# A decoder layer on eight cores: last down projection whole and last in the stream, busy matmuls before the second FFN

## Chip, cores and metric

One Trainium2 chip, all 8 NeuronCores. Each core computes 128 of the 1024 rows of the sequence, and the 128 rows ahead of them (the halo) as far as the attention window and the convolution need them; every core reads all weights from HBM. The cores exchange nothing. The metric is the device time of one execution in microseconds, that of the slowest core.

## The reference

```python
cond = silu(c)
mod = cond @ w_ada + b_ada              # 9 groups of 1024: shift, scale, gate for three stages
h = x * (1 + sc1) + sh1                                     # first block
x = LN1(ALPHA * x + 0.5 * (1 + g1) * swiglu(h, w1_gate_up, w1_down))
h = x * (1 + sc2) + sh2                                     # mixer
q, k, v, u, b_gate, c_gate = split(h @ w_in)
attn = sliding_window_attention(rope(q), rope(k), v, sinks) # window 128, 8 heads, 2 k/v heads
conv = b_gate * causal_conv3(c_gate * u)
x = LN2(ALPHA * x + (1 + g2) * (concat(attn, conv) @ w_out))
h = x * (1 + sc3) + sh3                                     # second block
x = LN3(ALPHA * x + 0.5 * (1 + g3) * swiglu(h, w2_gate_up, w2_down))
```

x is 1024 x 1024 f32; swiglu has an inner width of 2816: `(silu(g) * u) @ w_down` with `g, u = split(h @ w_gate_up)`.

## The kernel before

**The stream.** All weights come as one stream of 230 items of 128 x 1024 f32 (512 KB), numbered here from 0 in the order of `STREAM`. SyncE issues their DMAs in that order into 16 raw slots (`load`, L495). `raw_slots` gives each item the slot that is due free first, by the order `MIXER_ENDS` for the items of the mixer, and an item is issued when the one before it in its slot has been released: by the split (pieces of the two FFN blocks), by a sum (units of w_ada) or by TensorE (weights of the mixer, read as they are).

**Pieces and units.** The inner width of each FFN block is cut into 11 chunks of 256. A chunk has four gate-up pieces and two down pieces. Their products are made from split operands: ScalarE writes a rounded high part `w_hi` (`hi`, L925), VectorE the rest `w_lo` (`lo`, L1190), and TensorE adds three fast products (`three`, L517 to L519). There are 12 slots of split pieces. A unit of w_ada (72 of them) is multiplied by the condition and summed on VectorE (`sum_unit`, L1196). Mixer weights and activations are multiplied unsplit, as f32, and leave two records per matmul in the trace (`direct`, L532; L776; `project`, L874).

**Order.** Every engine has its order written out by hand; waits are on semaphores. In the first block both tiles (own, halo) go through all chunks. Its last chunk's gate-up pieces are items 106, 107, 109 and 111, its down pieces 113 and 115, with units between; two of these (112 and 114) are the first of the late units `LATE`, the scale and shift of the third stage. Then come q, k/v, b, u and c weights (116 to 146), the eight output weights (147 to 150, 156 to 159) and, from 160 on, second-block pieces; the first four of those, `SECOND[0:4]`, are items 127, 128, 134, 135. `SECOND[4:8]`, the gate-up pieces of chunk 1, are items 160 to 163. The stream ends with the gate-up pieces of chunk 10 (214 to 217), the down pieces of chunk 9 (218, 219), gate units (220, 221), the down pieces of chunk 10 (222, 223), and six gate units (224 to 229).

**Between mixer and second block.** VectorE gates the convolution (L1573), sums five late units, makes the columns of stage 3 (`affine_cols`), splits `SECOND[4:8]`, and only then takes norm 2: `ln_sums` waits for the first half of the projection, then for the whole (`s_dhalf`, `s_out`). `late_scale` gets a root from ScalarE. Rows 0 to 511 of the columns are normalised by VectorE, the rest by ScalarE (`late_h_rows`), TensorE transposes them (`turn_late`, L558), both engines modulate and split them (`late_h_hi`, `late_h_lo`), and the gate-up matmuls of chunk 0 begin.

**End.** Per chunk TensorE does gate-up (24 matmuls), a transpose of the product of the chunk before, and that chunk's down (12 matmuls). The last down goes by halves of the output; `ln_sums` for norm 3 starts on the first half, with the gate rows that `turn_gate` and `gate_copy` make from all eight gate units' sums. Two stores end the kernel.

## Time and profile before

| | |
|---|---|
| median of 2 runs | 402.8 us (402.35 to 403.25) |
| profiled execution | 404.28 us |
| its span, slowest core (7) | 402.5 us |
| spans of cores 0 to 6 | 400.8, 399.5, 397.1, 399.8, 399.2, 399.1, 399.5 us |
| PE, DVE, ACT busy | 362.9, 331.4, 195.3 us |
| raw weights read | 230 items of 512 KB |

The span is from the first to the last instruction of a core. Where no core is named, rows are of core 7. PE is TensorE, DVE VectorE, ACT ScalarE, SP SyncE. A matmul's row has a duration longer than its step, as matmuls are pipelined; the distance of two starts is the step.

### The profile page before, as it was taken

What the parts mean: (1) busy time and instruction counts of PE and PEld (TensorE: products, weight loads), DVE (VectorE), ACT (ScalarE), POOL (GpSimd) and SP (SyncE); (2) the same over time, 40 slices, a digit from 0 to 9 for tenths busy, and PEclk for the clock granted to TensorE, in tenths of its full rate; (3) what the DMA queues carried; (4) which work ended last, traced back from release to release, by engine and by line L of the source; (5) the groups of instructions that cost most, each with busy time, mean ns of one, the idle gap of its engine ahead of it and who ended that gap; (6) DMA issues with size and microseconds to landing.
All of it is one profiled execution on the core that took longest, in us unless ns stands there. A gap on an engine that the chain in (4) does not pass through costs nothing.

```text
span 402.5 us, 4779 instructions; the slowest of 8 cores (397.1 to 402.5 us)
## 1 busy us (share of the span) xinstructions
PE 362.9 (90%) x1632; PEld 282.9 (70%) x1632; DVE 331.4 (82%) x560; ACT 195.3 (49%) x290; POOL 0.2 (0%) x4
## 2 busy tenths in 40 slices
PE   4289979999999999998899999999599999999891
PEld 2278757778888888886688576884276888888670
DVE  0799887689789998988577967978889999999777
ACT  2435437554444455444314263433498677877330
POOL 0000000000000000000000000000000000000000
PEclk9779998999999999999899999999889999999997
DMA  7999999999999999999999997999999999999911
GB/s 204 330 343 332 308 318 344 329 339 301 330 335 336 307 319 324 337 325 333 314 344 302 294 304 226 321 318 311 340 321 337 337 313 327 302 343 335 325 42 52
DMA packets 34322, 122.80 MB, mean 305 GB/s; under 512 B 3949, under 2 KB 4333, under 8 KB 34298
## 3 DMA queue, kind: packets, MB, share of 16 engines
q1 hardware_dynamic: 33866, 122.36, 93.6%
q8 instruction: 13, 0.21, 0.2%
q10 hardware_dynamic: 432, 0.14, 0.2%
q14 instruction: 11, 0.09, 0.1%
HBM read 121.96 MB, written 0.52 MB: 304 GB/s over the span
## 4 chain that ended last, share of the span: by engine, by line
PE 48%; DMA 27%; DVE 17%; ACT 3%; issue 2%; SPq 2%; DVEq 0%; ACTq 0%
DMA raw<-weights_dram 27%; PE banks L517 12%; PE banks L519 11%; PE banks L518 11%; DVE w_lo L1190 6%; PE banks L532 5%; DVE raw L1196 4%; PE banks L776 4%; ACT w_hi L925 3%; SPq L495 2%; PE banks L599 1%; DVE banks L1292 1%; DVE x_own L1293 1%; DVE a_lo L1283 1%; DVE prod L1279 1%
## 5 line engine op out<-in xcount | busy, mean ns | idle before, releaser
L1190 DVE TENSOR_TENSOR w_lo<-raw,w_hi 128x1024 fp32r<-128x1024 f32 x132 | 157.0, 1222 | 23.3 <-ACT w_hi L925 22.4
L925 ACT ACTIVATE w_hi<-raw 128x1024 fp32r<-128x1024 f32 x132 | 134.7, 1055 | 55.7 <-DMA raw<-weights_dram 48.8
L517 PE MATMUL banks<-w_hi,h_hi_lo 128*128 128x512 f32 x264 | 107.8, 408 | 16.3 <-DVE w_lo L1190 15.9
L519 PE MATMUL banks<-w_hi,h_hi_lo 128*128 128x512 f32 x264 | 104.8, 397 | 0.0
L518 PE MATMUL banks<-w_lo,h_hi_lo 128*128 128x512 f32 x264 | 104.5, 396 | 0.0
L1196 DVE SCALAR_TENSOR_TENSOR raw<-raw,cond_row 128x1024 f32<-128x1024 f32 x72 | 86.7, 1220 | 12.5 <-DMA raw<-weights_dram 12.0
L517 PEld LDWEIGHTS banks<-w_hi,h_hi_lo 128*128 128x128 f32 x264 | 50.9, 193 | 29.0 <-issue 14.9
L519 PEld LDWEIGHTS banks<-w_hi,h_hi_lo 128*128 128x128 f32 x264 | 50.6, 192 | 11.2
L518 PEld LDWEIGHTS banks<-w_lo,h_hi_lo 128*128 128x128 f32 x264 | 51.0, 193 | 9.9
L517 PE MATMUL banks<-w_hi,a_hi 128*128 128x512 f32 x132 | 54.1, 410 | 2.8 <-DVE a_lo L1283 2.0
L519 PE MATMUL banks<-w_hi,a_lo 128*128 128x512 f32 x132 | 52.0, 394 | 0.0
L518 PE MATMUL banks<-w_lo,a_hi 128*128 128x512 f32 x132 | 52.0, 394 | 0.0
L931 ACT ACTIVATE sg<-banks 128x256 f32<-128x256 f32 x33 | 12.7, 384 | 44.6 <-PE banks L519 44.5
L517 PEld LDWEIGHTS banks<-w_hi,a_hi 128*128 128x128 f32 x132 | 25.2, 191 | 8.8 <-DVE a_lo L1283 2.9
L519 PEld LDWEIGHTS banks<-w_hi,a_lo 128*128 128x128 f32 x132 | 25.1, 190 | 5.6
L518 PEld LDWEIGHTS banks<-w_lo,a_hi 128*128 128x128 f32 x132 | 25.3, 191 | 5.0 <-issue 0.2
L937 ACT ACTIVATE a_hi<-banks 128x256 fp32r<-128x256 f32 x33 | 12.6, 382 | 27.4 <-PE banks L599 21.8
L1279 DVE TENSOR_TENSOR prod<-sg,banks 128x256 f32<-128x256 f32 x33 | 13.7, 417 | 11.9 <-ACT sg L931 9.7
L1283 DVE TENSOR_TENSOR a_lo<-banks,a_hi 128x256 fp32r<-128x256 f32 x33 | 13.9, 421 | 5.5 <-ACT a_hi L937 5.1
L532 PE MATMUL banks<-raw,h_own 128*128 128x512 f32 (+1 forms) x48 | 18.1, 523 | 0.0
L943 ACT ACTIVATE h_hi_lo<-gate_row,affine 128x256 fp32r<-128x256 f32 x8 | 4.8, 601 | 24.8 <-DVE affine L1215 24.8
L776 PE MATMUL banks<-h_own,raw 128*128 128x130 f32 x128 | 15.4, 278 | 0.0
(155 smaller groups left out, 237.7 us busy)
## 6 DMA issues: line engine op xcount, KB each, us to landing
raw<-weights_dram SPq DMA_DIRECT2D x230, 512.0 KB, 18.7
x_own<-x_dram SPq DMA_DIRECT2D x1, 512.0 KB, 5.8
x_halo<-x_dram SPq DMA_DIRECT2D x1, 512.0 KB, 7.5
out_dram<-x_own SPq DMA_DIRECT2D x2, 256.0 KB, 2.1
mask<-mask_dram SPq DMA_DIRECT2D x1, 128.0 KB, 17.8
cols<-cols_dram ACTq DMA_DIRECT2D x1, 70.5 KB, 6.3
ident<-ident_dram ACTq DMA_DIRECT2D x1, 64.0 KB, 2.0
gate_row<-rows_dram SPq DMA_DIRECT2D x1, 48.0 KB
```

The source lines that it names most:

```text
L517: pe.matmul(ps, st_hi, mv_hi, start=first, stop=False)
L518: pe.matmul(ps, st_hi, mv_lo, start=False, stop=False)
L519: return pe.matmul(ps, st_lo, mv_hi, start=False, stop=last)
L532: return pe.matmul(ps, mixer_h(tile, k), w_raw, start=k == 0, stop=k == KT - 1)
L776: mm = pe.matmul(bank[6 + i % 2][:, 2 * P * m:2 * P * m + P + 2], w_raw[:, k % 4, at], h_own[:, k, :], start=k == 0, stop=k == KT - 1)
L925: act.activation(w_hi[:, i % SPLIT_SLOTS, :], raw_place(n), ACT.Copy).then_inc(s_hi, 1)
L931: act.activation(sg[:, p % 2, :], gu_bank(p)[:, 0:CHUNK], ACT.Silu).then_inc(s_sg, 1)
L937: act.activation(a_hi[:, p % 2], prodT_bank(p), ACT.Copy).then_inc(s_ahi, 1)
L1190: dve.tensor_tensor(w_lo[:, s, :], raw_place(n), w_hi[:, s, :].bitcast(F32), ALU.subtract).then_inc(s_lo, 1)
L1196: dve.scalar_tensor_tensor(raw_place(n), raw_place(n), 1.0, cond_row[:], ALU.mult, ALU.mult, accum_out=sums[:, u:u + 1]).then_inc(s_unit, 1)
L1279: dve.tensor_tensor(prod[:, p % 2, :], sg[:, p % 2, :], gu_bank(p)[:, CHUNK:], ALU.mult).then_inc(s_prod, 1)
L1283: dve.tensor_tensor(a_lo[:, p % 2], prodT_bank(p), a_hi[:, p % 2].bitcast(F32), ALU.subtract).then_inc(s_alo, 1)
```

## The change

- The last down (chunk 10 of the second block) is not split. Its two weight items are laid out by halves of the output, item 228 for columns 0 to 511 and 229 for the rest, and stand last in the stream, behind all eight gate units (220 to 227). ScalarE copies the transposed product to `last_act`; `last_down` does two f32 matmuls for each half.
- Behind the projection TensorE does `BUSY` = 13 matmuls of 256 columns on split piece `SECOND[0]`, whose result nobody reads (`keep_busy`).
- The second half of the projection is cut into two of 256 columns, in banks of their own; `ln_sums` for norm 2 takes three parts, with statistics of 256 columns. The first three of the eight output weights are used for all parts, then the other five part by part; the gating of the convolution gives way by halves.
- The first block's last chunk has its gate-up pieces as items 106 to 109 and its down pieces as 111 and 113; the two late units are items 114 and 115, summed just before and just behind the sums of norm 1.
- In the mixer, `MIXER_ENDS` has another order: C1.1 and the first output weight take the slots of the k/v pieces, the next two those of units 140 and 141. ScalarE splits `SECOND[2:4]` right after the first k/v copy, ahead of the halo's modulation and the gate copies. VectorE sums units 140 and 141 after the rope of the halo. TensorE does the fourth convolution input and the turn of b ahead of values and probabilities.
- In the second block VectorE makes the low part of the first activation ahead of chunk 0's fourth piece, one residual row per chunk, and the gate sums in groups of 4, 2 and 2.
- ScalarE fetches the Silu table right after the root of norm 2; the bias column of the norm is made after the first normalised part.
- Three small constant tensors come in one DMA; the condition is spread by a column of ones that VectorE sets.

```diff
-END_UNITS = EARLY_UNITS[LEAD + IN_LOOP * (LAG0 - FIRST):] + LATE[:2]
+END_UNITS = EARLY_UNITS[LEAD + IN_LOOP * (LAG0 - FIRST):]
+BUSY = 13
...
-MIXER_ENDS = [*LATE[2:7], *SECOND[:2], *Q, LATE[7], *SECOND[2:4], *LATE[8:10], *KV, LATE[10], *B, *UC[0], *UC[1],
+MIXER_ENDS = [*LATE[:7], *SECOND[:2], *Q, LATE[7], *SECOND[2:4], *KV, *LATE[8:11], *B, *UC[0], *UC[1],
...
-    out += with_units(FC - 1, END_UNITS) + MIXER
+    g, d = gate_pieces(FC - 1), down_pieces(FC - 1)
+    out += [END_UNITS[0], *g, END_UNITS[1], d[0], END_UNITS[2], d[1]] + MIXER
     for c in range(FC - 1):
-        out += second_pieces(c) + (GATE2[:2] if c == FC - 3 else [])
-    out += GATE2[2:]
+        out += second_pieces(c)
+    out += GATE2 + LAST_DOWN
...
+            def last_down(p):
+                pe.wait_ge(s_alast, 1)
+                for i in range(2):
+                    wait_loaded(pe, LAST_DOWN[i])
+                    for f in range(FT):
+                        mm = pe.matmul(down_banks(p)[i], last_act[:, f, :],
+                                       raw_place(LAST_DOWN[i])[:, HALF * f:HALF * (f + 1)], start=False, stop=f == FT - 1)
+                    mm.then_inc(s_down if i else s_dhalf, 1)
...
+            def keep_busy():
+                pe.wait_ge(s_rowuse, 4)
+                wait_lo(pe, SECOND[0])
+                hi, lo = w(SECOND[0], HALF)
+                for i in range(BUSY):
+                    pe.matmul(gu_bank(G2), hi[:, 0, 0:P], hi[:, 1], start=True, stop=True)
...
+            conv_inputs(3)
+            turn_b()
             values(0)
+            turn_probs(2)
             values(1)
-            conv_inputs(3)
-            turn_probs(2)
             turn_probs(3)
-            turn_b()
...
-            for k in OUT_ORDER[:-3]:
+            for k in OUT_ORDER[:3]:
+                pe.wait_ge(s_cprod, (k - PAIRS) // 2 + 1)
+                project(k, 0)
+                project(k, 1)
+                project(k, 2).then_inc(s_part, 1)
+            for k in OUT_ORDER[3:]:
...
-            for k in OUT_ORDER[-3:]:
-                project(k, 1).then_inc(s_out if k == OUT_ORDER[-1] else s_part, 1)
+            for k in OUT_ORDER[3:]:
+                mm = project(k, 1)
+            mm.then_inc(s_quarter, 1)
+            for k in OUT_ORDER[3:]:
+                project(k, 2).then_inc(s_out if k == OUT_ORDER[-1] else s_part, 1)
+            keep_busy()
...
             copy_kv(OWN)
+            hi(SECOND[2])
+            hi(SECOND[3])
+            modulate((1, HALO, 0))
+            modulate((1, HALO, 1))
             gate_copy(1, 0)
             gate_copy(1, 1)
-            modulate((1, HALO, 0))
-            modulate((1, HALO, 1))
-            hi(SECOND[2])
-            hi(SECOND[3])
...
-            sum_units(LATE[8:10])
             rope_k(HALO)
             residual(1, 0)
-            sum_units(LATE[10:11])
+            sum_units(LATE[8:11])
...
+                parts = [(0, HALF, s_dhalf, li + 1), (HALF, D, whole, count)]
+                if li == 2:
+                    parts[1:] = (HALF, HALF + CHUNK, s_quarter, 1), (HALF + CHUNK, D, whole, count)
...
-                if c:
+                if c > 1:
                     act_lo(p - 1)
-                else:
+                elif c == 0:
                     lo(SECOND[10])
                     lo(SECOND[11])
-                if 0 < c < FC - 1:
+                if c == FC - 1:
+                    sum_units(GATE2[4:6])
+                elif c:
+                    for m in n[:2]:
+                        lo(m)
+                product(p)
+                if c == 0:
                     lo(n[0])
                     lo(n[1])
-                elif c:
-                    sum_units(GATE2[5:7])
-                product(p)
...
+                    lo(n[2])
+                    act_lo(p)
+                    lo(n[3])
...
                 if c == FC - 2:
-                    sum_units(GATE2[2:5])
+                    sum_units(GATE2[:4])
...
-            sum_units(GATE2[7:])
+            sum_units(GATE2[6:])
             gate_columns(2)
-            act_lo(G2 + FC - 1)
```

## Rows read from the trace of the kernel before

**Rows 1.** Page, part 2: DMA engines, busy tenths in 40 slices

```profile
DMA  7999999999999999999999997999999999999911
```

**Rows 2.** Busy us by stretch: PE, PEld, DVE, ACT, POOL, clock, DMA share, GB/s

```profile
240.00:250.00 10.00, 9.98 (x43) 6.23 (x42) 7.72 (x15) 4.21 (x8) 0.00 (x0) 1.00 0.74 219
```

**Rows 3.** Chain that ended last: start us, us, what

```profile
272.59 8.97 DMA raw<-weights_dram
...
307.08 0.50 PE banks L517
...
359.04 19.48 DMA raw<-weights_dram
```

**Rows 4.** Timeline of ACT: start us, us, what, [idle before <-releaser]

```profile
192.36 1.06 ACT L925 ACTIVATE w_hi<-raw 128x1024 fp32r<-128x1024 f32 x1 [2.40 <-DMA raw<-weights_dram]
...
281.59 1.06 ACT L925 ACTIVATE w_hi<-raw 128x1024 fp32r<-128x1024 f32 x1 [0.21 <-DMA raw<-weights_dram]
...
378.55 1.06 ACT L925 ACTIVATE w_hi<-raw 128x1024 fp32r<-128x1024 f32 x1 [0.74 <-DMA raw<-weights_dram]
```

**Rows 5.** Timeline of PE, end of the first block

```profile
191.27 0.50 PE L517 MATMUL banks<-w_hi,h_hi_lo 128*128 128x512 f32 x1 [1.63 <-DVE w_lo L1190]
...
194.73 0.50 PE L517 MATMUL banks<-w_hi,h_hi_lo 128*128 128x512 f32 x1 [1.80 <-DVE w_lo L1190]
...
197.06 0.63 PE L518 MATMUL banks<-w_lo,a_hi 128*128 128x512 f32 x1
...
197.49 0.63 PE L519 MATMUL banks<-w_hi,a_lo 128*128 128x512 f32 x1
```

**Rows 6.** Timeline of PE, second block

```profile
307.08 0.50 PE L517 MATMUL banks<-w_hi,a_hi 128*128 128x512 f32 x1 [0.80 <-DVE a_lo L1283]
...
376.65 0.50 PE L517 MATMUL banks<-w_hi,a_hi 128*128 128x512 f32 x1 [1.21 <-DVE a_lo L1283]
...
379.55 0.39 PE L517 MATMUL banks<-w_hi,h_hi_lo 128*128 128x512 f32 x1
...
387.64 0.44 PE L599 MATMUL banks<-ident,prod 128*128 128x128 f32 x2 [0.87 <-DVE prod L1279]
```

**Rows 7.** Timeline of DVE, mixer

```profile
240.09 2.36 DVE L1190 TENSOR_TENSOR w_lo<-raw,w_hi 128x1024 fp32r<-128x1024 f32 x2 [2.95 <-ACT w_hi L925]
```

**Rows 8.** Timeline of PE, projection to second block

```profile
271.52 7.11 PE L874 MATMUL banks<-raw,sg 128*128 128x512 f32 x16 [0.51 <-issue]
...
290.03 1.97 PE L558 MATMUL banks<-ident,x_own 128*128 128x128 f32 x8 [4.54 <-DVE x_own L1257]
...
292.43 0.76 PE L517 MATMUL banks<-w_hi,h_hi_lo 128*128 128x512 f32 x1 [0.42 <-DVE h_hi_lo L1273]
```

**Rows 9.** DVE: norm 2 in the timeline; products (page, part 5)

```profile
283.82 0.69 DVE L1292 TENSOR_TENSOR banks<-banks,gate_row 128x512 f32<-128x512 f32 x1
...
288.04 0.21 DVE L1316 BATCH_NORM_AGGREGATE ln_s<-ln_s 128x2 f32<-128x12 f32 x1
...
L1279 DVE TENSOR_TENSOR prod<-sg,banks 128x256 f32<-128x256 f32 x33 | 13.7, 417 | 11.9 <-ACT sg L931 9.7
```

**Rows 10.** Timeline of ACT, first Silu of the second block

```profile
297.40 1.28 ACT L931 ACT_TABLE_LOAD   x1
```

**Rows 11.** Core 0: timelines of ACT and PE

```profile
191.88 1.06 ACT L925 ACTIVATE w_hi<-raw 128x1024 fp32r<-128x1024 f32 x1 [2.84 <-DMA raw<-weights_dram]
...
291.38 0.77 PE L517 MATMUL banks<-w_hi,h_hi_lo 128*128 128x512 f32 x1 [0.90 <-DVE h_hi_lo L1273]
...
376.03 0.50 PE L517 MATMUL banks<-w_hi,a_hi 128*128 128x512 f32 x1 [0.28 <-DVE a_lo L1283]
```

**Rows 12.** Core 0: busy time by stretches

```profile
290.00:294.00 4.00, 3.10 (x10) 2.35 (x9) 3.77 (x11) 3.90 (x8) 0.00 (x0) 0.53 1.01 341
...
294.00:298.00 4.00, 4.00 (x12) 3.08 (x11) 4.00 (x4) 3.51 (x4) 0.00 (x0) 0.61 1.02 337
```

**Rows 13.** Timeline of DVE, norm 3, second half

```profile
393.93 0.68 DVE L1292 TENSOR_TENSOR banks<-banks,gate_row 128x512 f32<-128x512 f32 x1
```

More of the change, by code:

```diff
@@ L135, in ffn2_order @@
         out += gate_pieces(c, 1) + down_pieces(c - 1, 1)
-    return out + down_pieces(FC - 1, 1)
+    return out
 SECOND = ffn2_order()
+LAST_DOWN = down_pieces(FC - 1, 1)
 def between():
@@ L614, in down @@
                         for f in range(FT):
-                            n = down_piece(c, f, second)
+                            n = down_piece(c, f)
                             hi, lo = w(n, D)
@@ L910, in _ @@
             turn_gate(2, 1)
-            down(p)
+            last_down(p)
             spread_row(bank[0], 4, 0)
@@ L1149, in _ @@
                 hi(n)
-            warm_table(ACT.Sqrt)
+            fetch_table(ACT.Sqrt, 0)
             root(2)
+            fetch_table(ACT.Silu, 1)
             late_h_rows()
@@ L1283, in act_lo, with ln_sums @@
                 dve.tensor_tensor(a_lo[:, p % 2], prodT_bank(p), a_hi[:, p % 2].bitcast(F32), ALU.subtract).then_inc(s_alo, 1)
[L1285 to L1295 removed]
+            def ln_sums(li, stage, tile, places, whole, count):
+                s = ln_s[:, li, STATS:]
+                parts = [(0, HALF, s_dhalf, li + 1), (HALF, D, whole, count)]
+                if li == 2:
+                    parts[1:] = (HALF, HALF + CHUNK, s_quarter, 1), (HALF + CHUNK, D, whole, count)
+                for ps, (first, last, done, n) in zip(places, parts):
+                    at = slice(first, last)
+                    dve.wait_ge(s_gate, 2 * stage + 1 + first // HALF)
+                    dve.wait_ge(done, n)
+                    step(dve.tensor_tensor(ps, ps, gate_row[:, stage, at], ALU.mult))
+                    step(dve.scalar_tensor_tensor(x[tile][:, at], x[tile][:, at], ALPHA, ps, ALU.mult, ALU.add))
+                    wide = CHUNK if li == 2 else HALF
+                    for a in range(first, last, wide):
+                        i = a // wide
+                        step(dve.bn_stats(s[:, 6 * i:6 * i + 6], x[tile][:, a:a + wide]), a + wide == D)
             def ln_scale(li):
                 s = ln_s[:, li, :]
[L1300 removed]
+                step(dve.bn_aggr(s[:, 12:14], s[:, STATS:STATS + 12]))
                 mean, var, v, r, t, y = (s[:, i:i + 1] for i in (12, 13, 14, 17, 20, 21))
@@ L1572, in _ @@
             dve.wait_ge(s_bT, 1)
-            dve.tensor_tensor(conv, conv, quarters(6), ALU.mult).then_inc(s_cprod, 1)
+            for i in range(2):
+                at = slice(2 * i, 2 * i + 2)
+                dve.tensor_tensor(conv[:, at], conv[:, at], quarters(6)[:, at], ALU.mult).then_inc(s_cprod, 1)
             sum_units(LATE[11:])
@@ L1657, in weight_items @@
     mixer.append(pieces(np.concatenate([w_out[h] for h in heads] + [w_out[ATTN_W:]], 0), 1))
+    last = slice(CHUNK * (FC - 1), CHUNK * FC)
+    second = ffn(w2, d2)
+    second[-1] = d2[last].reshape(FT, P, 2, HALF).transpose(2, 1, 0, 3).reshape(FT, P, PIECE)
     ada = [w_ada.T.reshape(N_UNITS, P, D)]
-    return np.concatenate(ffn(w1, d1) + mixer + ffn(w2, d2) + ada, 0)[STREAM]
+    return np.concatenate(ffn(w1, d1) + mixer + second + ada, 0)[STREAM]
 def kernel(x, c, positions, w_ada, b_ada, ffn1_w_gate_up, ffn1_w_down, ln1_g, ln1_b, w_in, conv_w, attn_sinks, w_out,
```

119 lines of the change are left out of this document (55 added, 64 removed).

## Prediction

> **What bounds the kernel now.** I read the slices of the page first: the DMA line stands at 9 from the second slice to the last two [rows 1], so the 230 items of 512 KB are one stream that hardly ever pauses. It does in two places: the stretch from 240 to 250 us has the DMA engines 0.74 busy [rows 2], and in the last two slices (10 us each) the stream has run out while work goes on. Then the chain of waits: it runs through the stream until item 111 lands, through TensorE up to the end of the mixer, through the stream again until item 163 lands (8.97 us from 272.59), through TensorE from 307 us on, and once more through the stream from 359.04 to 378.5 [rows 3]. So three things take turns, the stream, TensorE and, in the two places where a layer norm stands alone, VectorE. The change must be followed from one hand-over to the next; a gain in one stage counts only up to the next one that the stream gates.
>
> The pace of the stream comes from its landings, as ScalarE sees them [rows 4]: item 163 at 281.59 and item 223 at 378.55, thus 60 items in 96.96 us, 1.616 us each. From item 111 (192.36) to item 163 it was 89.23 us for 52 items, 1.716 each: 5.2 us were lost, most of it in the pause at 240 to 250 us.
>
> **First part: order at the end of block 1.** The two stalls of TensorE before 191.27 and 194.73 (1.63 and 1.80 us by the row's own count) wait for the splits of the last two gate-up pieces of chunk 10; the matmuls right behind stand 0.43 us apart at half clock [rows 5] where they stand 0.24 apart at full clock (12 from 376.65 to 379.55 [rows 6]). These pieces were items 109 and 111 and become 108 and 109, one and two landings earlier, so at about 187.3 and 188.9; with 1.06 us on ScalarE and 1.2 us on VectorE the splits end at 189.6 and 191.2, when TensorE would want them (189.5 and 191.1). Both stalls go, 3.4 to 3.7 us, and with them the slow stretch behind: eight matmuls at 0.43 for 0.24, 1.5 us. The pieces of the last first-block down move up by two places too and are covered. TensorE reaches the mixer about 5 us earlier on this core, 3 to 3.5 on cores whose clock did not fall. The two late units that leave this region are summed around the norm, 1.2 us each, beside TensorE's own work; their slots are those of two B pieces, whose matmuls come after the transposes of the halo. I cost this at nothing; if VectorE had no room there, it would be 1.2 us each.
>
> **Second part: slots in the mixer.** I wrote out which item takes over which slot. The pause at 240 to 250 comes from items 144 and 145, which wait until the second-block pieces 2 and 3 are split: VectorE idles 2.95 us for ScalarE ahead of 240.09 [rows 7], because ScalarE copies gates and modulates the halo first. The change splits them right after the first k/v copy, some 3 us earlier, on top of the 5; the two output weights behind move to slots freed by the k/v pieces. All of these are then issued before their predecessor in the stream lands, so I take the whole pause as gone. The cost is that the halo's modulation comes 2 us later; the k/v matmuls of the halo start 1 to 2 us after it, which covers it. Bounds: nothing of the 5.2 us comes back, or all. I take all, since the queue then holds several items throughout. Item 163 lands at 192.36 + 52 x 1.616 = 276.4 instead of 281.59.
>
> **Third part: projection, norm 2 and busy matmuls.** The projection is 16 matmuls of 512 columns, 13.9 us, in two rows like the one shown (16 records in 7 us, two records for a matmul, so 0.87 us each) [rows 8]. Cutting the second half into two of 256 columns leaves that sum. TensorE starts it at about 266.2 (the 5 us, and 0.3 from the order of the transposes), so the first half is there at 275.8. But the norm stands on VectorE behind the split of item 163: 276.4 + 2.2 = 278.6, later than the first half. So the norm is gated by the stream and not by TensorE, and a finer cut only costs. Two parts of 512 take 4.22 us from 283.82 to 288.04 [rows 9]. Ops of 256 columns take 0.42 us for 0.69 [rows 9], so each 256 part is about 1.35 us and the first half with two statistics 2.25: 4.95 us, 0.73 more. The Trainium skill, page "VectorE: DVE Perf Modes", section on the TRN2 errata, says that each instruction pays a fixed extra latency and advises tiles of 512 elements or more. The trace agrees (0.42 is more than half of 0.69), and by that rule the cut is a loss wherever VectorE is the one that is late.
>
> The busy matmuls: 13 of 256 columns. None of this kind and width stands in the trace; bounds are 0.12 us each (half of 0.24) and 0.22 (half of 0.43), so 1.5 to 2.8 us; I take 1.5, they start at full clock. They run from about 280.2 to 281.7, with nothing waiting behind them, as the next transposes wait for the norm until about 285.4. They cost nothing. Do they keep the clock? Before, TensorE idles 4.54 us ahead of 290.03, and the first matmuls of block 2 stand at 0.43 [rows 8]. In the new order idleness is 285.4 - 281.7 = 3.7 us, and from the end of solid work to the first block-2 matmul it is 287.8 - 281.7 = 6.1 us, against 6.9 before. That is too alike to bank on; I take the clock as before. The Silu table (1.28 us) moves from ahead of the first Silu, where it was covered [rows 10], to behind the root; it ends about when ScalarE's share of the norm is due: 0 to 0.4 us, I take 0. The scale for ScalarE made one op later gives VectorE 0.13.
>
> Block 2 starts at 276.4 + (292.43 - 281.59) + 0.73 - 0.13 = 287.8, 4.6 us earlier. On core 0, second slowest at 400.8, item 111 landed at 191.88 and block 2 began at 291.38 [rows 11]: 191.88 + 84.0 + 11.44 = 287.3, 4.1 earlier.
>
> **Fourth part: block 2 and its end.** The stall of 0.80 ahead of 307.08 goes, as the low part is made before the fourth piece and the residual. The one of 1.21 ahead of 376.65 goes, as gate sums leave its way (0.28 on core 0 [rows 11]), and the 0.87 ahead of 387.64 goes, as Silu and product of chunk 10 no longer stand behind two splits and the sums [rows 6]. Core 0 has only the 0.28. Unsplitting the last down takes 2 splits from ScalarE (2.1 us) and 2 from VectorE (2.4), both off the path now. On TensorE it is a loss: a half was 6 matmuls at 0.24, 1.4 us, and becomes 2 of 0.87 [rows 8], so the first half comes 0.3 later; the second half is covered by VectorE's three ops of 0.7 on the first, 2.1 us. The gate columns need all eight sums; the last gate unit is now item 227, landing at 276.4 + 64 x 1.616 = 379.8; two sums stand behind chunk 10's product (380.0), so columns are ready at 382.7 where TensorE wants them at 382: 0.7 more. Together +1.0. The last item, 229, lands at about 383, before TensorE asks for it (384.5). The tail from VectorE's second half to the end, 402.5 - 393.93 = 8.6 us [rows 13], is untouched.
>
> **Sum.** Core 7: -4.6 - 0.8 - 1.2 - 0.9 + 1.0 = -6.5, a span of 396.0. Core 0: -4.1 - 0.3 + 1.0 = -3.4, 397.4, now the slowest. The profiled execution took 404.28 for its span of 402.5, so 1.8 around it: 399.2. The median was 402.8, 1.5 below the profiled one; the same 5.1 off gives **397.7**, 1.3% faster. A measurement of this kernel tells about 2% from no change.
>
> **Rivals.** (A, 0.45) As above, 395.5 to 400.5 by the bounds of the pause and of single waits.
> (B, 0.20) The busy matmuls hold the clock. Core 0 runs at 0.53 of the clock from 290 to 294 us and 0.61 from 294 to 298 [rows 12]: 6.9 us at half clock, 5.7 of them in block 2, 2.8 us lost, so 394.9. For it: both slow stretches of core 7 stand behind idle TensorE. Against: an idle gap of nearly 4 us remains. The Trainium skill, page "TensorE: Matmul & The Clock Gate", section "HAM oscillation", has waits for DMA bring the clock to half and asks for uninterrupted work; by it the filler helps the more, the less of a gap follows it, which is rather the next rival's case than mine.
> (C, 0.12) The norm is not gated by item 163, because the stream gains more once the queue is full. Then the thirds do their work: last quarter at 280.2, norm sums done at 281.6 instead of 283.6, the gap after the busy matmuls 1.7 us, clock held: 397.7 - 2.0 - 2.8 = 392.9.
> (D, 0.17) The time earned on TensorE is waited away and item 163 lands as before, as it did with less of a pause on other cores. Left are 0.3 to 2 us in block 2 against 0.7 and 1.0: 402.5.
> (E, 0.06) **Slower.** The stream's end is exposed. Before, the last six items were only gate units; now the last down waits for item 229. It decides from a landing later than 391.8 (393.93 less 1.8 of matmuls and 0.3). Were the pace of items 111 to 163 with their pause, 1.716, that of all the rest, it would land at 192.4 + 118 x 1.716 = 394.9, VectorE's second half would start at 396.7 and the time be 405.1. Against it speaks that block 2 kept 1.616 for 60 items in a row.
>
> The likeliest is A. The range takes in B, most of C and D: 393.2 to 402.3. Faster by over 2% means below 394.7: C, a bit under half of B, a little of A, 0.24. Slower by over 2%, above 410.9: 0.02.
>
> **What would show it.** No idle TensorE over 0.5 us between 186 and 200 us and the clock at 1.00; DMA above 0.95 from 240 to 250; item 163's high part at 276 to 277; the first half of the norm starting behind the split of that item and not behind a matmul; block 2 from 287 to 288 with 0.43 us steps; last-down halves 1.7 us apart. The prediction is wrong if the pause stays, if the clock is full at the start of block 2, or if TensorE waits for item 229.

## The result, and the profile after

The changed kernel takes 399.2 us (median of 11 runs, nine of them from 398.05 to 399.96), the kernel before 403.36 us beside it on the same chip (10 runs). The ratio is 0.9891, 95% interval [0.9869, 0.9912]: 1.1% faster, within the 2% that count as no change here. The forecast was 397.7.

Four chips took part. I call them A (the two kernels alone), B, C and D (the three groups of experiments). In some executions all cores of a die run at 0.81 to 0.95 of TensorE's clock, whatever the kernel (on chip C in every run of the kernel before), so what is compared below is the **mean core**: the mean span of all core executions with a clock of 0.96 or more, with its standard error (cores taken as independent). No ratio to the kernel before is given on chip C.

The page of the profiled execution (399.29 us) first; it is that of the slowest core, 1:

```profile
span 397.5 us, 4831 instructions; the slowest of 8 cores (393.2 to 397.5 us)
...
PEclk9779989999999999999999999999999999999996
DMA  7999999999999999999999999999999999999911
```

The stream now ends two slices before the end as before [rows 1]. On core 7 the pause at 240 to 250 us is gone, 0.98 busy for 0.74 [rows 2] (columns as there: PE, PEld, DVE, ACT, POOL, clock, DMA share, GB/s):

```profile
240.00:250.00 10.00, 10.00 (x59) 6.64 (x58) 9.06 (x21) 4.72 (x15) 0.00 (x0) 1.00 0.98 330
```

The turn from the mixer to block 2, core 7, timeline of TensorE (start, us, engine, line, operation, idle time before it). It answers to [rows 8]:

```profile
266.83 6.29 PE L911 MATMUL banks<-raw,sg 128*128 128x512 f32 x20
...
280.52 3.34 PE L854 MATMUL banks<-w_hi 128*128 128x512 f32 x13
285.14 1.63 PE L574 MATMUL banks<-consts,x_own 128*128 128x128 f32 x8 [1.28 <-DVE x_own L1299]
287.28 0.47 PE L533 MATMUL banks<-w_hi,h_hi_lo 128*128 128x512 f32 x1 [0.51 <-DVE h_hi_lo L1318]
287.59 0.39 PE L534 MATMUL banks<-w_lo,h_hi_lo 128*128 128x512 f32 x1
287.82 0.40 PE L535 MATMUL banks<-w_hi,h_hi_lo 128*128 128x512 f32 x1
```

Two things are to be seen. The thirteen unread matmuls have **512 columns**, not 256, and take 3.34 us; and the first matmuls of block 2 follow each other in 0.23 us, the full clock, where they stood 0.43 apart before. This holds on cores 1, 2 and 7 of chip A; on core 0 the step grows to 0.43 after two faster ones, and on the other four it is 0.43 from the start.

ScalarE and VectorE of the same core ([rows 4, 9] before): item 163 lands at 276.25, its split ends as the norm's first half begins.

```profile
276.25 1.06 ACT L968 ACTIVATE w_hi<-raw 128x1024 fp32r<-128x1024 f32 x1 [0.65 <-DMA raw<-weights_dram]
```
```profile
277.34 1.23 DVE L1233 TENSOR_TENSOR w_lo<-raw,w_hi 128x1024 fp32r<-128x1024 f32 x1 [0.48 <-ACT w_hi L968]
278.48 0.69 DVE L1340 TENSOR_TENSOR banks<-banks,gate_row 128x512 f32<-128x512 f32 x1
...
283.22 0.26 DVE L1366 BATCH_NORM_AGGREGATE ln_s<-ln_s 128x2 f32<-128x24 f32 x1
```

Block 1's end ([rows 5] before) and block 2 ([rows 6]) on TensorE of core 7:

```profile
187.20 0.47 PE L533 MATMUL banks<-w_hi,h_hi_lo 128*128 128x512 f32 x1 [0.75 <-DVE w_lo L1233]
...
360.79 0.50 PE L533 MATMUL banks<-w_hi,a_hi 128*128 128x512 f32 x1 [1.33 <-DVE a_lo L1328]
...
370.25 0.50 PE L533 MATMUL banks<-w_hi,a_hi 128*128 128x512 f32 x1 [0.73 <-DVE a_lo L1328]
...
382.74 1.06 PE L583 MATMUL banks<-consts,gate_col 128*128 128x128 f32 x8 [0.74 <-DVE gate_col L1279]
383.64 3.60 PE L660 MATMUL banks<-raw,gate_row 128*128 128x512 f32 x8
```

The two stalls at 191 and 195 are gone and one of 0.75 is left. The waits at 307, 376 and 387 are gone too, but two others stand at 360 and 370. There TensorE wants the activation of chunk 7 or 8, whose low part is queued on VectorE behind the split of the second down piece of the chunk that follows (items 213 and 219). On core 1, the slowest, such a wait lies on the chain that ended last: a transfer of 20.04 us from 348.71, the split, the activation, for which TensorE waits 1.27 us. The cores that held the clock wait most there: 1.27, 1.25 and 2.06 us on cores 1, 2 and 7, 0.45 on core 4, nothing on the other four.

Where the time went is seen best with the starts of four events, averaged over the eight cores of each profiled execution: the first matmul of q, the first of the projection, the first of block 2, and VectorE's last pair of operations. The column "24" is the time of the first 24 matmuls of block 2, "stalls" TensorE's idle time from 185 to 205 us.

| kernel, chip | stalls | q | projection | block 2 | 24 | last pair |
|---|---|---|---|---|---|---|
| before, A | 3.05 | 219.95 | 269.96 | 290.50 | 7.34 | 395.72 |
| after, A | 0.48 | 216.43 | 266.37 | 287.37 | 6.61 | 391.67 |
| no busy matmuls, B | 0 | 214.08 | 264.00 | 283.91 | 7.39 | 388.19 |
| 256 columns, B | 0 | 214.18 | 264.10 | 283.82 | 6.73 | 387.38 |
| after, C | 0 | 214.08 | 264.01 | 283.70 | 5.84 | 386.35 |
| old block-1 end, C | 1.39 | 215.08 | 265.01 | 284.60 | 5.64 | 387.00 |
| old mixer, C | 0 | 213.98 | 263.82 | 284.01 | 6.43 | 387.20 |
| before with busy, D | 2.99 | 219.10 | 269.11 | 289.50 | 6.38 | 394.32 |
| after, D | 0.16 | 215.87 | 265.80 | 286.61 | 6.46 | 390.30 |

On chip A 3.5 of the 4.05 us are there when q begins. From q to the projection every kernel takes 49.8 to 50.0 us. The first matmuls of q on core 7, before and after (each table row averages eight such cores of one execution):

```profile
221.51 3.60 PE L532 MATMUL banks<-raw,h_own 128*128 128x512 f32 x8
```
```profile
216.90 3.60 PE L548 MATMUL banks<-raw,h_own 128*128 128x512 f32 x8
```

What norm 2 waits for has changed. On core 0 of the kernel before item 163 landed early enough, and the norm waited for the projection:

```profile
277.57 1.06 ACT L925 ACTIVATE w_hi<-raw 128x1024 fp32r<-128x1024 f32 x1 [0.16 <-DMA raw<-weights_dram]
```
```profile
282.52 0.70 DVE L1292 TENSOR_TENSOR banks<-banks,gate_row 128x512 f32<-128x512 f32 x1 [0.38 <-PE banks L874]
```

So it was on cores 0 to 6 (landings from 275.0 to 278.3 us); only on core 7, with its landing at 281.59, did the norm begin behind the split. After the change it begins behind the split on all eight cores of chip A. The landing of item 163 moved from 277.25 to 276.28 us on the mean of the eight, 1.0 us, and by 5.3 on core 7.

### The profile page after: what moved, and what is told of

It is laid out like the page before. It is cut to its first block, busy times and chain, and to the rows that moved or that the text cites. A ratio compares the mean times of both kernels' runs of the same rounds, so it can differ in the third digit from the quotient of the medians.

```text
span 397.5 us, 4831 instructions; the slowest of 8 cores (393.2 to 397.5 us)
## 1 busy us (share of the span) xinstructions
PE 364.7 (92%) x1657; PEld 284.5 (72%) x1657; DVE 329.9 (83%) x563; ACT 193.7 (49%) x289; POOL 0.2 (0%) x4
## 4 chain that ended last, share of the span: by engine, by line
PE 44%; DMA 33%; DVE 13%; SPq 4%; ACT 3%; issue 2%; DVEq 0%; ACTq 0%
DMA raw<-weights_dram 33%; PE banks L533 11%; PE banks L535 10%; PE banks L534 10%; PE banks L548 5%; DVE w_lo L1233 4%; SPq L511 4%; PE banks L803 4%; DVE raw L1239 2%; ACT w_hi L968 2%; PE banks L615 1%; PE banks L588 1%; DVE x_own L1341 1%; DVE banks L1340 1%; DVE prod L1324 1%
## 5 line engine op out<-in xcount | busy, mean ns | idle before, releaser
L1233 DVE TENSOR_TENSOR w_lo<-raw,w_hi 128x1024 fp32r<-128x1024 f32 x130 | 155.4, 1221 | 22.5 <-ACT w_hi L968 21.4
L533 PE MATMUL banks<-w_hi,a_hi 128*128 128x512 f32 x128 | 51.9, 406 | 2.0 <-DVE a_lo L1328 1.3
L535 PE MATMUL banks<-w_hi,a_lo 128*128 128x512 f32 x128 | 50.1, 391 | 0.0
L534 PE MATMUL banks<-w_lo,a_hi 128*128 128x512 f32 x128 | 49.9, 390 | 0.0
L533 PEld LDWEIGHTS banks<-w_hi,a_hi 128*128 128x128 f32 x128 | 24.0, 188 | 8.4 <-DVE a_lo L1328 2.8
L535 PEld LDWEIGHTS banks<-w_hi,a_lo 128*128 128x128 f32 x128 | 24.0, 188 | 5.3
L534 PEld LDWEIGHTS banks<-w_lo,a_hi 128*128 128x128 f32 x128 | 24.1, 188 | 4.8 <-issue 0.2
```

The costliest lines, as they stand in the source:

```text
L533: pe.matmul(ps, st_hi, mv_hi, start=first, stop=False)
L534: pe.matmul(ps, st_hi, mv_lo, start=False, stop=False)
L535: return pe.matmul(ps, st_lo, mv_hi, start=False, stop=last)
L1233: dve.tensor_tensor(w_lo[:, s, :], raw_place(n), w_hi[:, s, :].bitcast(F32), ALU.subtract).then_inc(s_lo, 1)
```

## The experiments

My theory with the comparison of the two traces in hand, S, was that the gain comes from the stream without its pause and from the order around the mixer, and that block 2 is then held by the stream. Its rivals: C, the clock kept by the busy matmuls; E, the new end; T, the thirds (letters of this section, not those of the prediction's rivals). "Old" means: as in the kernel before. Most variants are the changed kernel with one part undone.

**No busy matmuls.**
```
-BUSY = 13
+BUSY = 0
```


> The changed kernel without its thirteen unread matmuls (BUSY = 0); its median is 399.2 us, 0.989 of the kernel before. Theory S (the stream): the gain comes from the transfers without a pause and from the order around the mixer, and the second block is then held by the transfer of the last down piece of chunk 9 (TensorE waited 1.33 and 0.73 us there on core 7 of the changed kernel, 1.27 on core 1), so a slower clock at its start is mostly waited away: 399.2 to 400.2 us, 0.989 to 0.992 of before. Rival C (the clock): the thirteen matmuls took 3.34 us on core 1 and kept its first matmuls of the second block at the full step; without them up to 6.8 us run at half clock as before, and all of it shows: 400.7 to 402.5 us, 0.993 to 0.998. In the trace both expect 4.3 to 5 us of idle TensorE ahead of the transposes and a step of 0.43 us at the start of the second block; they differ in the waits at 360 to 371 us, which S expects gone or smaller.

Measured: 395.61 us, 0.9887 [0.987, 0.9904] of the kernel before on chip B (400.41). Core 3, TensorE:

```profile
280.86 1.53 PE L574 MATMUL banks<-consts,x_own 128*128 128x128 f32 x8 [3.50 <-DVE x_own L1299]
282.97 0.77 PE L533 MATMUL banks<-w_hi,h_hi_lo 128*128 128x512 f32 x1 [0.58 <-DVE h_hi_lo L1318]
283.54 0.63 PE L534 MATMUL banks<-w_lo,h_hi_lo 128*128 128x512 f32 x1
283.96 0.63 PE L535 MATMUL banks<-w_hi,h_hi_lo 128*128 128x512 f32 x1
```

The step is 0.43 at once, and the 24 matmuls take 8.52 us on this core, 7.39 on the mean. By its ratio S was right, but only against another chip's changed kernel. The rows say more: up to the projection this execution and that of the changed kernel on chip C agree to 0.01 us (264.00 and 264.01), behind it the one without busy matmuls loses 0.21 to block 2 and 1.55 in the 24, and ends 1.84 later. The waits at 360 to 371 that S relies on are absent here but for one of 0.47 on one core, and on chip C. So by these rows C holds. That is a comparison across two chips.

**Busy matmuls of 256 columns**, the width that I had assumed.
```
-pe.matmul(gu_bank(G2), hi[:, 0, 0:P], hi[:, 1], start=True, stop=True)
+pe.matmul(gu_bank(G2)[:, 0:256], hi[:, 0, 0:P], hi[:, 1, 0:256], start=True, stop=True)
```


> The same thirteen unread matmuls, but of 256 columns (they read and write the first 256), as the prediction took them; in the changed kernel they have 512. They should take 1.5 to 1.7 us in place of 3.1 to 3.3, and leave 2.7 to 4.5 us idle ahead of the transposes where the changed kernel leaves 0.85 to 2.98. The prediction's own step said that the clock at the start of the second block is then as in the kernel before (first matmul 0.76 us, step 0.43). Theory S: 399.2 to 400.2 us. Rival C: the clock is lost for 1.4 to 2.8 us, 400.5 to 402 us.

Measured: 0.9857 [0.9838, 0.9876] of before; mean core 391.30 +- 0.18 us, with none 392.35 +- 0.15. Core 7:

```profile
278.37 1.89 PE L854 MATMUL banks<-w_hi 128*128 128x256 f32 x13
282.13 2.09 PE L574 MATMUL banks<-consts,x_own 128*128 128x128 f32 x8 [1.87 <-DVE x_own L1299]
284.27 0.77 PE L533 MATMUL banks<-w_hi,h_hi_lo 128*128 128x512 f32 x1
```

The first matmuls are slow here too, as my prediction had it: four to seven of the 24 on each core, with no fill 4 to 14. The 24 take 6.73 us for 7.39. So even the short fill is worth 1.05 us (+- 0.23) on the mean core of the same chip, and "the clock as before" was wrong for either width.

**The second norm in halves.**
```
-out_places = (bank[2], bank[3][:, 0:CHUNK], bank[0][:, 0:CHUNK])
+out_places = (bank[2], bank[3])
...
-mm.then_inc(s_quarter, 1)
```


> The changed kernel with the second norm's sums in halves of 512, as in the kernel before (second half of the projection in one bank, statistics in two groups); TensorE's columns are the same. The prediction put the thirds at 0.73 us of VectorE. In halves, the first half begins behind the split at 278.5 and ends at 280.6 (0.69 + 0.69 + 0.75 by the rows of the changed kernel), the projection is whole at 280.5, and the second half ends at 282.7 instead of 283.2. Theory S: the second block begins 0.5 us earlier and waits for the stream as much longer: 398.7 to 399.2 us. Rival T (the thirds pay, since the last one needs less after the projection's end): 0.3 to 0.8 us slower, 399.5 to 400.0.

Measured: 0.9902 [0.9885, 0.9919] of before; mean core 391.66 +- 0.21. VectorE of core 0 with halves, then of core 7 of the changed kernel on chip C, with thirds:

```profile
275.93 0.69 DVE L1339 BATCH_NORM_STATS2 ln_s<-x_own 128x6 f32<-128x512 f32 x1
278.31 0.70 DVE L1334 TENSOR_TENSOR banks<-banks,gate_row 128x512 f32<-128x512 f32 x1 [1.69 <-PE banks L911]
...
280.49 0.21 DVE L1360 BATCH_NORM_AGGREGATE ln_s<-ln_s 128x2 f32<-128x12 f32 x1
```
```profile
276.69 0.43 DVE L1345 BATCH_NORM_STATS2 ln_s<-x_own 128x6 f32<-128x256 f32 x1
277.86 0.43 DVE L1340 TENSOR_TENSOR banks<-banks,gate_row 128x256 f32<-128x256 f32 x1 [0.74 <-PE banks L911]
...
279.25 0.26 DVE L1366 BATCH_NORM_AGGREGATE ln_s<-ln_s 128x2 f32<-128x24 f32 x1
```

The last part waits for TensorE in both, and behind its last matmul 2.18 us are needed with halves, 1.39 with thirds. From the projection to block 2 it is 20.3 us on cores 0, 1, 6 and 7 with halves, 19.6 on seven cores with thirds: the thirds gain 0.70. T was right, S and my prediction wrong, on chips where the norm's end waits for TensorE. The two profiles are of two chips; no run on chip B has the thirds with 13 matmuls of 512 columns, so the gain is shown as a stretch and not as a time.

**The old end**: last down split and ahead of six gate units, the other two behind chunk 8.
```
-        out += second_pieces(c)
-    out += GATE2 + LAST_DOWN
+        out += second_pieces(c) + (GATE2[:2] if c == FC - 3 else [])
+    out += GATE2[2:]
...
-            last_down(p)
+            down(p)
```


> The changed kernel with the end of the kernel before: the last down pieces split in three and ahead of six of the eight last gate units in the stream, their first two behind chunk 8, the sums of those units where they stood. The prediction gave the new end 1.0 us net of the stalls on core 7 and nothing on core 0. Theory S: 399.2 to 400.2 us, 0.989 to 0.992 of before. Rival E (the end is where the gain comes from): 401.5 us or more, 0.995 or above. In the trace: a wait for the last activation ahead of the last down product is back, and the wait of 0.74 us for the gate columns is gone.

Measured: 397.87 us in the one run of which all cores count, which gives no interval (399.42 to 400.76 before); mean core 392.79 +- 0.30 against 396.22 +- 0.17 before. The four cores of the profile that count (0, 1, 4 and 5) take 105.3 us from the start of block 2 to the last pair (103.1 to 108.0), the changed kernel on chip C 102.65 on the mean. Core 4, TensorE and then VectorE:

```profile
368.04 0.52 PE L531 MATMUL banks<-w_hi,a_hi 128*128 128x512 f32 x1 [2.28 <-DVE a_lo L1315]
```
```profile
365.28 1.22 DVE L1226 SCALAR_TENSOR_TENSOR raw<-raw,cond_row 128x1024 f32<-128x1024 f32 x1
...
366.42 1.22 DVE L1226 SCALAR_TENSOR_TENSOR raw<-raw,cond_row 128x1024 f32<-128x1024 f32 x1
...
367.57 0.42 DVE L1315 TENSOR_TENSOR a_lo<-banks,a_hi 128x256 fp32r<-128x256 f32 x1
```

The activation stands behind two gate sums on VectorE, and TensorE waits 2.28 us; on the mean of the four cores such waits come to 2.5 us. The one run is 0.995 of before (399.78), which is E's size, but the mean core is 0.991 of it, which is S's: the time does not decide between the two, the rows show the wait. The same order cost less in the kernel before: there its waits from 370 us on come to 0.57 us on the mean of eight cores (both counts without waits under 0.3 us). On these traces the old end costs the more, the earlier TensorE reaches it. It is not where the gain of the whole comes from, but without the new end much of that gain would have been waited away.

**The changed kernel again, on chip C.**

> The changed kernel as it is, beside three variants on one chip: 0.989 of the kernel before, as in its first timing (0.9869 to 0.9912). The runs without the thirteen matmuls (0.9887) and with 256 columns (0.9857) were on another chip than the changed kernel's own; should it come out at 0.986 here, the 256 columns gain nothing over it.

Measured: 393.13 us, mean core 390.06 +- 0.15; the kernel before 395.65 +- 0.34 (26 cores): 5.6 us, more than on chip A. TensorE waits 0.44 us ahead of the transposes on seven of eight cores, and all seven hold the full clock.

**The order, without three other parts**: no busy matmuls, halves, old end (the three edits above together). The new start and the new first products of block 2 stay in.

> Of the change only the order of the stream, of block 1's end and of the mixer, with the merged loads of the constants: no thirteen matmuls, the second norm in halves, the end of the kernel before. Theory S (the gain is the stream without a pause and the order): 0.989 to 0.993 of before, most of the whole change. Rival (the gain is the sum of small ones, of which the clock and the end make more than half): 0.994 to 1.0. In the trace S expects item 163 at 275 to 278 us and no pause of the DMAs between 240 and 250.

Only ten cores count. Their mean is 391.8 +- 0.6: 1.7 us behind the changed kernel, 3.9 ahead of the one before. This favours S's size, the order, but ten cores are few. It also shows that the parts don't add up: the three edits undone singly cost about 2.3, 1.6 and 2.7 us against the mean core of chip C (390.06; 0.6 less each, should chip B be as much slower as its kernel before), together 1.7.

**The old end of block 1.**
```
-    out += [END_UNITS[0], *g, END_UNITS[1], d[0], END_UNITS[2], d[1]] + MIXER
+    out += with_units(FC - 1, END_UNITS) + MIXER
```
`END_UNITS` has `LATE[:2]` again, and VectorE sums five units between the last splits.


> The changed kernel with the end of block 1 in its old order (five units among the last pieces in place of three, the two units of the next group not first in the mixer). The prediction gave this order 3.4 to 3.7 us of stalls and 1.5 us of clock on core 7, an arrival of TensorE at the mixer 3 to 5 us earlier, and then said that the transfers, not TensorE, set the end of the mixer. Theory S: the stalls at 191 to 197 are back, TensorE's lag shrinks while it waits for the stream in the mixer, 0 to 1.5 us slower than the changed kernel. Rival (block 1's end is the source): 3 us or more slower.

Measured: mean core 391.47 +- 0.15, 1.4 us slower than the changed kernel. Two stalls are back, on core 7:

```profile
187.33 0.50 PE L532 MATMUL banks<-w_hi,h_hi_lo 128*128 128x512 f32 x1 [0.55 <-DVE w_lo L1232]
189.61 0.50 PE L532 MATMUL banks<-w_hi,h_hi_lo 128*128 128x512 f32 x1 [0.61 <-DVE w_lo L1232]
```

1.39 us of stalls on the mean, q 1.0 later, the projection 1.0 later, block 2 0.9 later. The size is S's, the reason is not: none of it is waited away in the mixer. The transfers do not pause here either: from 240 to 250 us the DMA engines are 0.95 to 1.03 busy on the eight cores.

**The old mixer**: slots, ScalarE's and VectorE's order, values and turns.
```
-MIXER_ENDS = [*LATE[:7], *SECOND[:2], *Q, LATE[7], *SECOND[2:4], *KV, *LATE[8:11], *B, *UC[0], *UC[1],
+MIXER_ENDS = [*LATE[:7], *SECOND[:2], *Q, LATE[7], *SECOND[2:4], *LATE[8:10], *KV, LATE[10], *B, *UC[0], *UC[1],
...
             copy_kv(OWN)
+            gate_copy(1, 0)
+            gate_copy(1, 1)
+            modulate((1, HALO, 0))
+            modulate((1, HALO, 1))
             hi(SECOND[2])
             hi(SECOND[3])
-            modulate((1, HALO, 0))
-            modulate((1, HALO, 1))
-            gate_copy(1, 0)
-            gate_copy(1, 1)
```


> The changed kernel with the mixer's old order: the slots handed on in the old order of release, ScalarE's gate copies ahead of the modulations and splits, VectorE's sums of two late units ahead of the rotation, TensorE's values and turns of probabilities in the old places. Theory S: the pause of the transfers at 240 to 250 us is back, item 163 lands 4 to 5 us later, and the kernel is 3.5 to 5 us slower than the changed one (0.998 to 1.001 of before). Rival: what the transfers lose there is made up by a reserve, 0 to 1 us slower.

Measured: 393.76 us, mean core 390.51 +- 0.20, 0.45 +- 0.25 slower. S fell. The pause does not come back; cores 7 and 1, as windows:

```profile
240.00:250.00 10.00, 10.00 (x74) 7.92 (x73) 7.57 (x21) 4.42 (x13) 0.00 (x0) 1.00 0.98 323
```
```profile
235.00:240.00 5.00, 4.98 (x22) 3.24 (x21) 4.93 (x13) 1.15 (x3) 0.00 (x0) 1.00 0.93 242
240.00:250.00 10.00, 10.00 (x68) 7.41 (x67) 7.45 (x21) 4.69 (x14) 0.00 (x0) 1.00 1.00 339
```

What is lost lies behind the mixer: TensorE is idle for 1.05 to 1.07 us ahead of the transposes for 0.44, and four of eight cores lose the clock, so the 24 take 6.43 us for 5.84.

**The kernel before with the busy matmuls.** The same `keep_busy` behind its projection, nothing else.

> The kernel before with nothing added but the thirteen unread matmuls of 512 columns behind its projection. Theory S (the stream, as first stated): nothing, 0.998 to 1.002 of before. Theory C (now the likelier, from the core-by-core rows): without them the first 24 matmuls of the second block took 7.34 us on the mean of the kernel before and 7.39 in the changed kernel without them, with them 5.84 on an undisturbed chip; so 1.5 to 1.8 us on each core, 0.9955 to 0.9965 of before, and the idle time ahead of the transposes falls from 4.3 to about 1.1 us.

Measured: 402.03 us, 0.9982 [0.9962, 1.0003] of before on chip D; mean core 397.75 +- 0.18 for 398.15 +- 0.13. Core 1, then the window of core 0:

```profile
281.47 3.56 PE L827 MATMUL banks<-w_hi 128*128 128x512 f32 x13
286.31 1.20 PE L559 MATMUL banks<-ident,x_own 128*128 128x128 f32 x8 [1.29 <-DVE x_own L1267]
288.45 0.47 PE L518 MATMUL banks<-w_hi,h_hi_lo 128*128 128x512 f32 x1 [0.94 <-DVE h_hi_lo L1283]
```
```profile
240.00:250.00 10.00, 9.98 (x49) 6.37 (x48) 7.73 (x19) 3.47 (x7) 0.00 (x0) 1.00 0.83 236
```

The clock holds on four of eight cores, and yet the gain is 0.4 +- 0.2 us, which is S's size. The four cores that hold it wait 1.2 us where the others wait 0.8 (at 302 to 306), and all four again near 372 or 383 (0.33 to 1.55), of the others one; in that kernel the next waits are ready to take what the clock gives. The pause of the transfers stands here, with the old order at both places.

**The old start and the old first products** of block 2. The early fetch of the Silu table, the place of the bias column, the new order of the output weights and the gating of the convolution by halves were not undone in any run.
```
-            act.dma_start(consts[:], t["consts"][:, :]).then_inc(s_const, 16)
+            act.dma_start(ident, t["consts"][:, 0:P]).then_inc(s_ident, 16)
+            act.dma_start(cols, t["consts"][:, CONST_COLS:CONST_POS]).then_inc(s_const, 16)
+            act.dma_start(consts[:, CONST_POS:], t["consts"][:, CONST_POS:]).then_inc(s_const, 16)
...
-                if c > 1:
+                if c:
                     act_lo(p - 1)
```


> The changed kernel with the start of the kernel before (three loads of constants, of which TensorE waits for the identity) and with VectorE's old order in the first chunks of the second block. Undoing the other parts one by one gave back 1.4, 0.45 and 1.7 us of the 5.6 by which the mean undisturbed core became faster; these two are the parts left. From rows: the first product of the second block waits 0.80 us again, and the first rows of h on ScalarE come at 14.5 us instead of 13.6 on the mean of eight cores. If that lead is carried to the end, 1.3 to 2.0 us slower than the changed kernel; if the lead at the start is used up by the stream, 0.6 to 1.0.

Measured: mean core 394.50 +- 0.22 against 393.75 +- 0.25 of the changed kernel beside it: 0.75 +- 0.33 us. The wait of 0.8 us at 300 is back on all eight cores, which is the size of the loss. q begins at 216.16 for 215.87, so of the lead at the start 0.3 is left.

**Gate columns between the two halves of the last down**, a step beyond the change.
```
+            last_down(p, 0)
             turn_gate(2, 0)
             turn_gate(2, 1)
-            last_down(p)
+            last_down(p, 1)
```


> A step further: TensorE does the first half of the last down product before it turns the gate columns, and the second half behind them. In the changed kernel it waits 0.74 us for the columns on every core, with the last activation long ready (0.39 us of copying, begun 0.9 us after the turn). Expected: that wait gone, the second half ends 0.7 us earlier, VectorE takes up the third norm 0.5 to 0.7 us earlier, and the kernel is 0.5 to 0.7 us faster than the changed one. Rival: the gate rows, copied later behind the first half, become what the norm waits for, and nothing or less than 0.2 us is gained.

Measured: 396.91, 397.14 and 398.68 us in the runs of which all cores count, the changed kernel 397.22, 397.28 and 398.59; mean core 393.30 +- 0.27 for 393.75 +- 0.25. Core 1:

```profile
381.21 0.40 PE L535 MATMUL banks<-w_hi,a_lo 128*128 128x512 f32 x1
381.44 1.88 PE L659 MATMUL banks<-raw,gate_row 128*128 128x512 f32 x4
383.16 1.04 PE L583 MATMUL banks<-consts,gate_col 128*128 128x128 f32 x8
384.03 1.88 PE L659 MATMUL banks<-raw,gate_row 128*128 128x512 f32 x4
```
```profile
391.22 1.41 DVE L1686 SCALAR_TENSOR_TENSOR x_own<-x_own,ln_s,banks 128x512 f32<-128x512 f32 x2
```

The same two events in the changed kernel on this chip, core 0:

```profile
379.93 0.40 PE L535 MATMUL banks<-w_hi,a_lo 128*128 128x512 f32 x1
```
```profile
390.71 0.75 DVE L1686 SCALAR_TENSOR_TENSOR x_own<-x_own,ln_s,banks 128x512 f32<-128x512 f32 x1
```

The wait is gone on all cores. From the last split matmul to the last pair it is 391.22 - 381.21 = 10.01 us, in the changed kernel 390.71 - 379.93 = 10.78. The step itself gives the 0.7; the runs are too few to show it as time (0.45 +- 0.37).

**The changed kernel on chip D.**

> The changed kernel once more, as the base for the two variants and for the kernel before with busy matmuls on the same chip: 393 to 399 us by the chip's pace, 0.986 to 0.991 of before wherever the cores of both are undisturbed.

Measured: 0.987 [0.9818, 0.9923], mean core 393.75 +- 0.25, 4.4 us below the kernel before.

## Why the prediction was right, and where not

**First part, block 1's end: right.** The stalls went, 3.05 to 0.48 us on the mean of chip A, and q came 4.6 us earlier on core 7 (5 was said) and 3.5 on the mean of all (3 to 3.5), if spread from 0.7 to 5.6. One stall stayed that was said to go, 0.75 us on core 7 and up to 1.41 on core 1. On chip D, q moved by 3.2 us and the stalls by 2.8; on C, where this order alone was undone, by 1.0 and 1.4. By itself it was undone on C only; on A and D its larger size is read from the stalls, 2.6 and 2.8 us. What q gained beyond them on A, 0.9 us, was not split up; the new start may be part of it, worth 0.3 on chip D.

**Second part, slots of the mixer: the event right, its price wrong.** Item 163 landed at 276.25 for 276.4 said, without the pause. But I charged 5.2 us of the stream to the time, and in the kernel before they had cost next to nothing. They belonged to core 7 alone, the core that I read. TensorE is the bound from q to the projection: 221.51 to 271.52 on core 7 before, with the pause, is 50.01 us, and 216.90 to 266.83 after, without, is 49.93. What a late item 163 can hold up is the norm alone. From the projection to block 2 it is 20.38 or 20.39 us on four cores of the kernel before and 20.91 on core 7, so its landing cost 0.5 us there. That does not make the earlier landing worthless: had it stayed at 281.59, block 2 could not have begun before about 292.4 on this core (10.84 us behind it, as before), however early TensorE came, and the 4.6 us would have been waited away. This is an estimate from the rows; no run on chip A has the one without the other. With the old slots alone the pause stays away, with the old end of block 1 alone too (both on chip C); with the old orders at both places it is there (chips A and D). So the slots alone do not make it; that it comes from TensorE and VectorE being late is argued and not shown, as there is no profile of the kernel before at full clock on chip C.

**Third part: one step right, two wrong.** The norm was gated by the split of item 163, as said: it began at 278.48 for 278.6, and block 2 at 287.28 for 287.8 (core 0: 286.82 for 287.3). On six cores of chip A block 2 begins 11.03 us behind that landing, on the other two 11.3. This is where part of the gain of block 1 goes on chip A: the projection is 3.6 us earlier, block 2 3.1. On chip C TensorE's end sets it, as in the prediction's rival C, and the chip then shows what that rival described: thirds that pay and a held clock.
- *The thirds* were a loss of 0.73 in the sum. Where VectorE is late they are a loss, of 0.52: 278.48 to 283.22 is 4.74 us, for 4.22 in halves [rows 9]. Where TensorE is late they gain 0.70. The rule on larger tiles, from the Trainium skill, "VectorE: DVE Perf Modes", section on the TRN2 errata, holds for the sum of the operations (0.42 us for half of what takes 0.69); what counts here is what is left behind the last matmul, 1.39 us for 2.18.
- *The busy matmuls* were mis-sized and misjudged. I took 256 columns and 1.5 us; they are of 512 and take 3.3. Of "the clock as before" the runs showed the contrary: 24 matmuls in 7.34 us before, 6.61 after on chip A, 5.84 on C. By the prediction's own sign a full clock at the start of block 2 speaks against it, and on three cores of chip A the clock is full there. This is its rival B in kind, at 0.7 us on the mean of chip A (1.3 on core 7) for its 2.8. The rule of the Trainium skill, "TensorE: Matmul & The Clock Gate", section "HAM oscillation", that a wait between matmuls brings the clock down and work without one keeps it, fits: the variant without busy matmuls, idle for 3.5 to 4.0 us ahead of the transposes, began block 2 at half clock on all cores; the one with 256 columns, idle for 1.9 to 2.4, too but for less time; of the cores that were idle for 0.44 us none did.

**Fourth part: the sum near, its terms not.** The waits at 307, 376 and 387 went and the gate columns cost the 0.74 that I gave them. But two new waits, 1.33 and 0.73 us on core 7, stand behind the splits of the last down pieces of chunks 8 and 9, which I had not seen: block 2 catches up with the stream on chip A. They take what the clock gave, and stand longest on the cores that held it. From block 2's start to VectorE's second half core 7 took 101.50 us before [rows 6, 13] (393.93 - 292.43) and 100.44 after (387.72 - 287.28): 1.06 less where I said 1.9 less, so the near miss hides two terms missed, 1.3 gained by the clock and 2.1 lost to waits. And the new end was worth more than the stalls that I read off the kernel before, as the old one would have held up a TensorE that comes earlier, by 2.5 us on chip B.

**The total.** Core 7 came out at 396.5 (396.0 said), core 0 at 394.7 (397.4 said: its block 2 began 0.5 earlier than said, and from there it took 107.9 us for 109.4 where I had added 0.7, having left out its wait of 0.80 at 307 and a clock that gave it 1.1, the 24 in 7.22 us for 8.32). The slowest was core 1, for which I had no sum, with 397.5: its q came only 0.7 earlier, its item 163 landed at 278.19 (276.90 before), and it waits 1.27 at 371. That the slowest span, 397.4 said and 397.5 measured, and with it the profiled execution, 399.2 said and 399.29 measured, agree is luck, as they are of two different cores. The measured median of 399.2 is 1.5 above the forecast, within the range, and these 1.5 are the ones that I took off because the median of two runs (402.8) lay so far below the profiled 404.28; after the change it lies at the profiled execution, and over ten runs the kernel before has 403.36. In rival E the terms give 396.7 + 8.6 + 1.8 - 1.5 = 405.6 and not 405.1, which changes no chance. Left open: why block 1 stalls twice as long on chips A and D as on C. Core 7 moves 328 GB/s from 300 to 360 us on A, 330 on D and 332 to 334 on C, which fits a slightly slower stream but was not tested. No part was undone on chip A itself.

## What to carry to other kernels

Before a pause of the transfers is given a price, measure the stage that it lies in from TensorE's first to its last matmul: if that is the same on a core with the pause and on one without, the pause costs that stage nothing. Then look at the next point that a transfer gates, and ask what it will wait for once TensorE comes earlier: here that point passed from TensorE to the stream on seven cores of eight. Read more cores than the slowest, as its pause can be its own. Fill for an idle TensorE is worth what the next gated point leaves of it: 1.05 us for 13 matmuls of 256 columns (1.8 at the end of the profiled executions for 512 columns, across two chips) where nothing waited behind, 0.4 where the next waits stood ready; for the same reason a part undone by itself costs another amount than it brings to the kernel before. Whether a finer cut pays is decided by which engine comes last, and where the two are this close that can differ from chip to chip.

## What the hardware showed that I had not expected

- The mixer, from the first matmul of q to that of the projection, took 49.8 to 50.0 us on the mean of eight cores in all kernels of the table and on all four chips, while its start varied from 214.0 to 220.0.
- What the clock takes at the start of block 2 is graded by the fill: 24 matmuls in 7.39 us with none, 6.73 with 13 matmuls of 256 columns (1.89 us), 5.62 to 5.66 where it held.
- A norm over two widths: statistics of 256 columns take 0.43 us, of 512 0.69; their aggregate over four groups 0.26, over two 0.21.
- Chips differ by 0.7% in the time of the kernel before (403.36, 400.41 and 402.31 us on A, B and D), about as much as the change is worth; only kernels on one chip can be compared at this size.
